# Expert gates on one core: weighted one-hot columns on GpSimd, plain ones shared evenly by VectorE and ScalarE

**Trace summary.** One profiled execution on the slowest core, in us unless ns is written; L12 is line 12 of the kernel. 1 busy time (PEld: TensorE's weight loads), 2 busy tenths in 40 slices (PEclk: granted clock), 3 DMA queues, 4 the chain that ended last, 5 costly groups with the idle time before them and its releaser, 6 DMA issues.

```text
span 3590.4 us, 54264 instructions
## 1 busy us (share of the span) xinstructions
PE 3203.0 (89%) x20716; PEld 2884.0 (80%) x20716; DVE 2295.2 (64%) x4065; ACT 1702.0 (47%) x2930; POOL 27.2 (1%) x52
## 2 busy tenths in 40 slices
PE   7879987899998989977999979968787898998797
PEld 6579977888887789977988869957777797996697
DVE  4359989756665569899666665566665555554554
ACT  3245577545553644577455544454111444443443
POOL 0000000000000000000000000000000000000000
PEclk9689999999998999999999989989898898997899
DMA  5035532455565245522566555633000554562264
GB/s 181 23 112 183 182 112 89 132 188 194 193 194 170 68 145 188 167 87 83 171 194 194 194 176 165 188 95 126 6 1 9 166 186 156 186 188 80 94 190 139
DMA packets 136930, 501.81 MB, mean 140 GB/s; under 512 B 15328, under 2 KB 15344, under 8 KB 136416
## 3 DMA queue, kind: packets, MB, share of 16 engines
q1 hardware_dynamic: 131040, 477.16, 41.4%
q0 software_dynamic: 5632, 21.17, 1.8%
HBM read 497.22 MB, written 1.05 MB: 139 GB/s over the span
## 4 chain that ended last, share of the span: by engine, by line
PE 84%; DVE 9%; ACT 3%; issue 2%; DMA 1%; POOL 0%; DVEq 0%; ACTq 0%; POOLq 0%
PE bank L531 13%; PE bank L533 12%; PE bank L532 12%; PE bank L544 5%; PE bank L549 5%; PE bank L545 5%; PE bank L547 5%; PE bank L546 5%; PE bank L548 5%; PE bank L717 2%; PE bank L581 2%; PE bank L582 2%; DVE hot_j L1825 2%; PE bank L956 2%; PE bank L967 1%
## 5 line engine op out<-in xcount | busy, mean ns | idle before, releaser
L1561 DVE TENSOR_TENSOR w_lo<-w_raw,w_hi 128x1024 fp32r<-128x1024 f32 x910 | 1113.2, 1225 | 635.2 <-ACT w_hi L1069 625.1
L1069 ACT ACTIVATE w_hi<-w_raw 128x1024 fp32r<-128x1024 f32 x910 | 956.1, 1051 | 361.3 <-PE bank L533 178.8
L531 PE MATMUL bank<-xt_hi,w_hi 128*128 128x256 f32 x3872 | 1101.1, 284 | 25.4 <-DVE xt_lo L1571 13.5
L532 PE MATMUL bank<-xt_lo,w_hi 128*128 128x256 f32 x3872 | 1089.4, 281 | 0.0
L533 PE MATMUL bank<-xt_hi,w_lo 128*128 128x256 f32 x3872 | 1088.8, 281 | 0.0
L531 PEld LDWEIGHTS bank<-xt_hi,w_hi 128*128 128x128 f32 x3872 | 735.7, 190 | 34.7 <-DVE xt_lo L1571 16.8
L532 PEld LDWEIGHTS bank<-xt_lo,w_hi 128*128 128x128 f32 x3872 | 735.6, 190 | 3.7
L533 PEld LDWEIGHTS bank<-xt_hi,w_lo 128*128 128x128 f32 x3872 | 734.6, 190 | 0.0
L717 PE MATMUL bank<-hot_i,hot_j 128*128 128x128 f32 x1024 | 141.0, 281 | 93.4 <-DVE hot_j L1825 92.6
L717 PEld LDWEIGHTS bank<-hot_i,hot_j 128*128 128x128 f32 x1024 | 124.9, 192 | 104.6 <-DVE hot_j L1825 104.6
L544 PE MATMUL bank<-w_hi,act_hi 128*128 128x512 f32 x512 | 199.4, 389 | 2.7 <-DVE act_lo L1851 2.7
(11 more groups left out here) (441 smaller groups left out, 4543.2 us busy)
## 6 DMA issues: line engine op xcount, KB each, us to landing
w_raw<-in_peer_u SPq DMA_DIRECT2D x256, 512.0 KB, 3.3
w_raw<-in_peer_v SPq DMA_DIRECT2D x256, 512.0 KB, 3.4
w_raw<-in_ffn_in SPq DMA_DIRECT2D x176, 512.0 KB, 3.4
w_raw<-in_ffn_out SPq DMA_DIRECT2D x88, 512.0 KB, 4.1
w_raw<-in_w_qkv SPq DMA_DIRECT2D x24, 512.0 KB, 3.7
w_raw<-in_peer_q SPq DMA_DIRECT2D x16, 512.0 KB, 3.3
w_raw<-in_rw_rk SPq DMA_DIRECT2D x16, 512.0 KB, 3.4
w_raw<-in_kv_k SPq DMA_DIRECT2D x12, 512.0 KB, 4.2
```

The source lines that it names most:

```text
L531: e.matmul(out, wh, xh[:, k, :], start=k == 0, stop=False)
L532: e.matmul(out, wh, xl[:, k, :], start=False, stop=False)
L1069: e.activation(self.t.hi[m % SPLIT][:, :], self.t.raw[m % RAW][:, :], ACT.Copy).then_inc(s.weights_hi.tick(m), 1)
L1561: e.tensor_tensor(t.lo[m % SPLIT][:, :], t.raw[m % RAW][:, :], t.hi[m % SPLIT][:, :].bitcast(F32), ALU.subtract).then_inc(s.weights_lo.tic ...
```

**Timings so far.**

| | before |
|---|---|
| time, median of 3 runs | 3585.86 us (3584.91 to 3591.86) |
| the profiled execution | 3592.24 us, span 3590.4 us |
| busy: PE / DVE / ACT / POOL | 3203.0 / 2295.2 / 1702.0 / 27.2 us |
| chain that ended last | PE 84%, DVE 9%, ACT 3%; of it DVE `hot_j` L1825 2%, PE L717 2% |
| `hot_j` on VectorE (L1825) | 512 instructions, first start 469.7 us, last 1710.0 us |

**Computes.**

```python
def _peer(x, w_pq, sub_keys, u, v):
    ...
    g_s, g_i = lax.top_k(cand.reshape(T, PEER_HEADS, PEER_TOPK * PEER_TOPK), PEER_TOPK)
    expert_ids = jnp.take_along_axis(cand_ids.reshape(T, PEER_HEADS, PEER_TOPK * PEER_TOPK), g_i, axis=-1)
    gates = jax.nn.softmax(g_s, axis=-1).astype(x.dtype)
    ...
    def block(args):
        xblk, idb, gb = args
        u_sel = jnp.take(u, idb, axis=0)
        h = jax.nn.gelu(jnp.einsum('td,ted->te', xblk, u_sel), approximate=False)
        v_sel = jnp.take(v, idb, axis=0)
        return jnp.einsum('te,ted->td', gb * h, v_sel)
```

**Change tried.** GpSimd makes all of `hot_j`, in four buffers in place of two, so that it may run four groups ahead of TensorE. VectorE makes two rows of `hot_i` with one `tensor_tensor` on broadcast operands, and ScalarE two rows in place of three. TensorE waits for a third producer.

```diff
-N_HOT, BY_ACT = 4, 3
+N_HOT, BY_ACT = 4, 2
+HOT_J = 4
...
-                p.hot_j = [sb(c2, f"hot_j{layer}{i}", [P, N_HOT, P]) for i in range(2)]
+                p.hot_j = [sb(c2, f"hot_j{layer}{i}", [P, N_HOT, P]) for i in range(HOT_J)]
...
             e.wait_ge(*s.experts_s(("hot", layer, group)))
+            e.wait_ge(*s.experts_p(("hot", layer, group)))
...
-                last = e.matmul(bank[group % 4][:, i * P:(i + 1) * P], p.hot_j[group % 2][:, i, :],
+                last = e.matmul(bank[group % 4][:, i * P:(i + 1) * P], p.hot_j[group % HOT_J][:, i, :],
...
-            for i in range(BY_ACT, N_HOT):
-                e.tensor_scalar(p.hot_i[group % 2][:, i, :], t.iota, p.slot[:, 0, t0 + i:t0 + i + 1], None, ALU.is_equal)
-            for i in range(N_HOT):
-                at = slice(t0 + i, t0 + i + 1)
-                last = e.tensor_scalar(p.hot_j[group % 2][:, i, :], t.iota, p.slot[:, 1, at], p.slot[:, 2, at],
-                                       ALU.is_equal, ALU.mult)
-            last.then_inc(s.experts_v.tick(("hot", layer, group)), 1)
+            by_token = bcast(p.slot[:, 0, t0 + BY_ACT:t0 + N_HOT], 2, P)
+            e.tensor_tensor(p.hot_i[group % 2][:, BY_ACT:, :], bcast(t.iota, 1, N_HOT - BY_ACT), by_token,
+                            ALU.is_equal).then_inc(s.experts_v.tick(("hot", layer, group)), 1)
...
         self.load("keys0", t.peer[0].keys[:, :, :], dram["keys"][0])
+        self.hot_columns(0)
...
+    def hot_columns(self, layer):
+
+        e, s, t, p = self.e, self.s, self.t, self.t.peer[layer]
+        e.wait_ge(*s.experts_s(("chosen", layer, 1)))
+        for group in range(GATE_GROUPS):
+            if group >= HOT_J:
+                e.wait_ge(*s.experts_t(("gates", layer, group - HOT_J)))
+            for i in range(N_HOT):
+                at = slice(group * N_HOT + i, group * N_HOT + i + 1)
+                last = e.tensor_scalar(p.hot_j[group % HOT_J][:, i, :], t.iota, p.slot[:, 1, at], p.slot[:, 2, at],
+                                       ALU.is_equal, ALU.mult)
+            last.then_inc(s.experts_p.tick(("hot", layer, group)), 1)
```

More of the change, by code:

```diff
@@ L400 @@
     "experts_v": "VectorE's part of the experts",
+    "experts_p": "GpSimd's part of the experts",
     "act_hi": "ScalarE has rounded a hidden tile",
@@ L434, in __init__ @@
         s.experts_t, s.experts_s, s.experts_v = made["experts_t"], made["experts_s"], made["experts_v"]
+        s.experts_p = made["experts_p"]
         s.act_hi, s.act_lo = made["act_hi"], made["act_lo"]
@@ L2233, in run @@
         self.load("keys1", t.peer[1].keys[:, :, :], dram["keys"][1])
+        self.hot_columns(1)
         e.wait_ge(*s.used(begin["peer1", "v"] + NKEY - 1))
```

**Forecast.** TensorE's waits for one-hot rows in the gate stretches, 92.6 us, were all that could be won. ScalarE's release 0.42 us earlier, 64 times, gave 27 us: about 3559 us, predicted as 3560 us, range 3540 to 3700.

**After the run.** The edit cost 2.4% of the run time.

The changed kernel takes 3677.07 us (3667.92 to 3685.32), the kernel before, measured again beside it, 3588.86 us: 1.0244 times as long, 95% interval 1.0215 to 1.0272, or 88 us more. The profiled execution took 3685.32 us.

A forecast was written before the change was run, and what follows sets the result against it.

The forecast's parts named there:

- Where the kernel was bound: In the gate stretches TensorE waits 1.44 us per 6.30 us for one-hot rows; 92.6 us over both layers.
- The gain if GpSimd keeps up, 27 us: In the gate stretches ScalarE releases TensorE about 0.42 us earlier, 64 times: 27 us, about 3559 us.
- 0.73 us each ... it would fit: GpSimd must make 8 rows in 5.9 us, 0.73 us each; near twice VectorE's 0.28 us, it would fit.
- The rival: GpSimd and VectorE hold each other up when VectorE reads two SBUF operands: 3608 us at 0.6 us a row; 40%.

The follow-up runs named there:

- the rebalance alone: Kernel before, with VectorE making two rows of hot_i by one tensor_tensor and ScalarE two; all of hot_j stays on VectorE: 3587.24 us, 0.9992 times.

**Why the prediction was wrong.**

The main cause, measured: GpSimd makes a row of the weighted one-hot columns in 774 ns, three times VectorE's 257 ns ((1.11 - 0.34) / 3, from four in a row and the duration of one), and is held for 1.21 us more in each pair of groups (77.4 us in 64) beside VectorE's weight split, activation and one-hot columns. Eight rows in a pair are 8 x 0.774 = 6.19 us, just what a pair took before on average (396.2 us of gate stretches in 64 pairs); with the holding they are 7.40 us of a queue that never stands still. The 1.21 us more, 64 times, are 77 us; the two gate stretches (in which the one-hot rows are made) grew by 75 us, of 88 us in all. The other 13 us stand outside them and were not traced to a cause; in the profiled execution 12 us go with a lower TensorE clock in one passage.

- **Where the kernel was bound: right.** The prediction said that TensorE stood still for 1.44 us in each pair of groups, waiting for one-hot rows, and that could be won in part. With half of the rows on GpSimd and half on VectorE that wait fell to 1.06 us and the kernel took 3571.55 us against 3593.91 for the kernel before, ratio 0.9937 (0.9907 to 0.9966).
- **The gain if GpSimd keeps up, 27 us: right in size.** ScalarE's shorter part was to release TensorE 0.42 us earlier per pair. The run with half of the rows on GpSimd gained 22 us, the one in which GpSimd made one row of four (the others left stale) 17 us. In the latter ScalarE was last to finish and TensorE started 0.40 us earlier after the GELU (1.81 us for 2.21), as forecast; with half of the rows on each engine VectorE and ScalarE ended within 0.02 us of each other (1.70 and 1.72 us after it). With the shorter part of ScalarE alone, and all of `hot_j` left on VectorE, the kernel took 3587.24 us, no less than before, as VectorE then ended last (2.20 us).
- **"0.73 us each ... it would fit": wrong, and this is the step that failed.** The budget of 5.9 us for eight rows was worked out rightly (with GpSimd relieved, a pair took 377.9 / 64 = 5.90 us), but the price set against it, twice VectorE's time, had no row behind it: the kernel before had no arithmetic on GpSimd. The row takes 0.774 us alone, over the budget and enough to eat up the gain, and 0.93 us with what holds it, which makes the loss; the sum that gave 3560 us had put the holding at nothing. The Trainium skill ("GPSIMD Engine Reference", "Elementwise — side-by-side cycle accounting") has GpSimd at 1.96 times VectorE's time for an addition of 2048 columns; these traces show 3.0 times for a compare and multiply of 128 columns, and the measurement decides.
- **The rival was the mechanism, and was given 40%.** It had GpSimd held up by VectorE and 6.65 us per pair at 0.6 us a row. The parts came out as 6.19 us of rows in place of 4.8, and 1.21 us of holding in place of 1.85. The range of 3540 to 3700 us took this rival in, and so it holds the 3677 us measured though the forecast was faster. With the weight split left out of the stretches (one column filled in its place) the kernel took 3617.6 us, and the stretches lost 61.5 us: the holding is most of the loss. It was still 0.64% over the kernel before, 23.8 us: 13.4 us of that stand in the stretches, where rows were still held for 18 us; the rest was not traced.
- **What holds a row.** Beside a weight split rows take up to 2.1 us; beside the multiplication that reads PSUM they take their usual 0.79 us. The Trainium skill ("SBUF — State Buffer", "Who interferes with whom") says that a VectorE instruction with two SBUF inputs contends with GpSimd's reads; these traces agree (61.6 us beside the split). It is not the whole rule: with zeros filled in place of the split, by an instruction that reads nothing, 58 us were held all the same and the kernel took 3663.75 us. Nor is working in SBUF enough: two rows of `hot_j` that VectorE made itself, each from one SBUF tile, left GpSimd's row beside a split as long as it was (1.79 us with them and without), and held the others by less than 0.1 us. What a fill has in common with a two-input instruction stays open.
- **Running four groups ahead could not help**: GpSimd was busy in 468 of 471 us, so it had no time in which to build up a lead.
- **The clock was not the cause.** TensorE was granted 0.91 in the stretches in place of 1.00, but GpSimd's queue did not stand still for it, and with GpSimd relieved it was granted 0.96 to 0.99 again and the time came back.

**What to carry to other kernels.**

Before work moves to an engine that does none of it yet, measure one instruction of it there, and set it against what the consumer's beat leaves: here 0.774 us a row against a budget of 0.73. GpSimd's share should be sized with slack for what VectorE holds up: two rows in four made this kernel 0.6% faster, four made it 2.4% slower. Look among VectorE's instructions for those that read two SBUF tiles, and for long fills; here the multiplication with a PSUM operand left GpSimd undisturbed, and rows made from one SBUF tile held it by less than 0.1 us.

**What was not expected of the hardware.**

A fill of 1024 fp32 columns by VectorE (0.91 us, no input) holds GpSimd as a subtraction of two tiles does (1.23 us): rows of 0.79 us lasted up to 2.08 us beside it. It also goes the other way: 19 of 62 weight splits in the stretches of the changed kernel took over 1.30 us, up to 1.47 us, where in the kernel before all 62 took 1.23 us or less. Timeline of VectorE at one that starts during a row:

```profile
563.57 1.39 DVE L1566 TENSOR_TENSOR w_lo<-w_raw,w_hi 128x1024 fp32r<-128x1024 f32 x1 [0.61 <-ACT w_hi L1074]
```

TensorE's clock differs between executions outside the stretches. Some 200 matmuls, a passage of weight products that ends in the first scores of the second attention, in the kernel before, in the changed one, and in the one with the rebalance alone:

```profile
1164.70:1196.60 31.90, 31.33 (x203) 25.70 (x201) 16.34 (x19) 16.83 (x28) 0.00 (x0) 1.00 0.30 98
```

```profile
1204.90:1248.70 43.80, 43.23 (x203) 33.38 (x201) 17.53 (x20) 17.32 (x29) 0.00 (x0) 0.69 0.21 72
```

```profile
1165.00:1209.00 44.00, 43.43 (x204) 33.70 (x202) 17.54 (x20) 17.33 (x28) 0.00 (x0) 0.69 0.22 72
```

The mean of 0.69 is a mixture of 2.4 and 1.2 GHz, with the lower level granted for 27.3 us on end, and costs 12 us in this passage. It struck the profiled execution of the kernel with the rebalance alone too, which does nothing new on GpSimd and showed no difference in time, so it is not counted to the change. That is argued and not shown: of the seven profiled executions four had it, and in three of them GpSimd made every row of `hot_j`. What sets it off was not looked into.
